# A decoder block on eight cores: the first stage re-timed so that each step of a block has a turn of its own

## The chip, the cores and the metric

One Trainium2 chip; the program runs on all 8 cores, two cores for each of the 4 sequences of the batch. The time is device microseconds of the slowest core. A core has TensorE (PE; its weight loads are PEld), VectorE (DVE), ScalarE (ACT), GpSimd (POOL), SyncE (SP) and 16 DMA engines. There is no traffic between cores.

## The reference, cut to what matters

```python
u = rmsnorm(h, pre_norm_g[l])
proj = u @ w_in[l]
(cq, ckv, k_pe_raw, z_mla, fq, fk, fv, f_logit, z_fox, gate_a, gate_b) = jnp.split(proj, split_idx, axis=-1)
q = rmsnorm(cq, mla_q_norm_g[l]) @ w_uq[l]          # 16 heads of 64 + 32
kv = rmsnorm(ckv, mla_kv_norm_g[l]) @ w_ukv[l]      # 16 heads of 64 + 64
k_m = concat([k_nope, rope(k_pe_raw, pos)])         # and q_m the same way
o_mla = causal_block_attention(q_m, k_m, v_mla, MLA_SCALE)
y_mla = (o_mla * silu(z_mla)) @ w_br_mla[l]
cum = cumsum(log_sigmoid(f_logit + fox_forget_b[l]))
o_fox = causal_block_attention(fq, fk, fv, FOX_SCALE, cum)
y_fox = (o_fox * silu(z_fox)) @ w_br_fox[l]
mixed = (sigmoid(gate_a) * y_mla + sigmoid(gate_b) * y_fox) @ w_out[l]
h = h + rmsnorm(mixed, post_norm_g[l])
```

`h` is 16 meta tokens followed by 4096 real ones, 1024 wide; there are 16 heads in each of the two attention branches.

## The kernel before

A core keeps all tokens of its sequence that it needs as 33 blocks of 128 (`NB`), and owns every second one of them as queries (`own(blk)`: 2, 4, ... 32). There are three stages. The first one, which the change rewrites, turns every block of `x` into `uT` (normalised, transposed, bf16, kept in SBUF) and into its latent vectors. The second, the attention, is 16 units (8 head pairs for each branch) of 72 score groups each. Between the groups it has the projections of the units to come, which a planner (`attention_plan`) spreads by a budget of TensorE columns. The third is the branch and output projections.

In the first stage every block `b` goes through these steps, and the text uses these letters:

- **S(b)**: ScalarE squares and sums `x` (L751). **M(b)**: GpSimd adds epsilon and takes the power -1/2 (L1129, L1131).
- **X(b)**: VectorE multiplies `x` by that and by the gain, into `xn` (L872, two buffers). **T(b)**: TensorE transposes it, 8 matmuls (L527). **U(b)**: ScalarE copies the result to `uT` (L719, 128x1024).
- **L(b)**: TensorE makes the latents from `uT`, 8 matmuls of 432 columns for an own block and of 176 for another (L494, two PSUM banks). **Q(b)**: ScalarE squares and sums them (L769 for own blocks only, L770). **R(b)**: GpSimd takes their power (L1137, L1139).
- **A(b)**: VectorE scales them into `LT` (L910 for own blocks only, L911) and copies the last 48 columns (L832). **C(b)**: TensorE transposes them (L505), and VectorE copies that to `cqnT` and `ckvnT` (L832).

For every four blocks GpSimd also computes the rotary part of the keys (`pool_rope`), TensorE transposes it (L519) and VectorE copies it. From turn 14 on some turns also hold an early projection of the first attention unit: k, v, q and z of key classes 0 to 2 (L559, L563, L567, L553), copied out by ScalarE (k, half of q, the tanh of z) or VectorE.

All engines walk the same loop `for i in range(TURNS)`, each with its own steps of turn `i` in a fixed order, and semaphores between engines. Before the change, turn `i` holds on ScalarE S(i), an early copy, Q(i-2), U(i-1); on GpSimd M(i), R(i-2); on VectorE X(i-1), an early copy, A(i-3), the copies of C(i-5); on TensorE L(i-2), C(i-4), T(i-1), an early projection. A blocked step holds up everything behind it on its engine. SyncE issues the loads of `x`, five buffers deep, and the small saves and loads of the rotary rows. The 14 steps of `vector_angles` (VectorE, the rotary angles) run five ahead of the loop and two a turn in turns 1 to 5. `pool_ones` fills the columns of ones beside the values.

## Time and profile before

| | us |
|---|---|
| median of 3 runs (2025.70 to 2231.64) | 2026.08 |
| the profiled execution: time | 2027.68 |
| its span on the slowest core (core 5) | 2026.6 |
| spans of the eight cores | 2020.1 to 2026.6 |
| PE busy | 1867.0 (92%) |
| ACT busy | 1338.7 (66%) |
| DVE busy | 921.4 (45%) |
| POOL busy | 463.5 (23%) |

The span is the time from the first to the last instruction of the slowest core. The shares are averages over three stages with different limits: in the page's 40 slices of 50.7 us, PE is busy 2, 6, 6 and 6 tenths in the first four and 9 or 8 tenths in all others. The first score group starts at 167.93 us; what lies before that is the stage that the change rewrites. In a row of a timeline, "idle before <-X" is how long the engine had stood still and which instruction ended that.

### The profile page before, as it was taken

What the parts mean: (1) busy time and instruction counts of PE and PEld (TensorE: products, weight loads), DVE (VectorE), ACT (ScalarE), POOL (GpSimd) and SP (SyncE); (2) the same over time, 40 slices, a digit from 0 to 9 for tenths busy, and PEclk for the clock granted to TensorE, in tenths of its full rate; (3) what the DMA queues carried; (4) which work ended last, traced back from release to release, by engine and by line L of the source; (5) the groups of instructions that cost most, each with busy time, mean ns of one, the idle gap of its engine ahead of it and who ended that gap; (6) DMA issues with size and microseconds to landing.
All of it is one profiled execution on the core that took longest, in us unless ns stands there. A gap on an engine that the chain in (4) does not pass through costs nothing.

```text
span 2026.6 us, 34438 instructions; the slowest of 8 cores (2020.1 to 2026.6 us)
## 1 busy us (share of the span) xinstructions
PE 1867.0 (92%) x11239; PEld 949.9 (47%) x11239; DVE 921.4 (45%) x1523; ACT 1338.7 (66%) x1569; POOL 463.5 (23%) x735
## 2 busy tenths in 40 slices
PE   2666999999999999999999999999999998899998
PEld 1443544454445444544544454445445544444443
DVE  4575435543643364447344643554365332221127
ACT  3684677777777787778777777777777785511123
POOL 4574112111221122111111211211121111112432
PEclk9797999999999999999999999999999998999999
DMA  5542001100110010010001000110010022055318
GB/s 153 147 131 38 24 4 30 17 7 6 27 18 6 6 27 17 6 27 9 15 9 24 13 14 6 27 20 7 6 27 8 6 89 37 3 138 105 51 25 288
DMA packets 47085, 82.07 MB, mean 40 GB/s; under 512 B 10816, under 2 KB 24640, under 8 KB 46720
## 3 DMA queue, kind: packets, MB, share of 16 engines
q1 hardware_dynamic: 32016, 56.43, 8.9%
q0 software_dynamic: 14896, 23.43, 7.4%
...
## 4 chain that ended last, share of the span: by engine, by line
PE 77%; DVE 9%; issue 5%; ACT 4%; DMA 3%; POOL 2%; SPq 0%; DVEq 0%; ACTq 0%; POOLq 0%
PE ST L624 20%; PE OP L641 19%; PE PJ L578 6%; PE PJ L573 5%; PE PJ L553 5%; DVE REGM L832 3%; PE PJ L582 3%; PE OP L686 2%; PE ST L688 2%; PE PJ L688 2%; PE ST L686 2%; PE PJ L494 2%; ACT PTR L799 2%; DVE SM L969 1%; DVE SM L973 1%
## 5 line engine op out<-in xcount | busy, mean ns | idle before, releaser
L799 ACT ACTIVATE PTR<-ST 128x1024 bf16<-128x1024 f32 x1152 | 1149.4, 1024 | 401.3 <-PE ST L624 382.9
L832 DVE CAST REGF<-PJ 64x512 bf16<-64x512 f32 (+2 forms) x280 | 183.3, 655 | 459.1 <-PE PJ L573 187.7
L641 PE MATMUL OP<-PTR,REGF 128*128 128x512 bf16 (+3 forms) x1344 | 343.9, 348 | 11.2 <-POOL PTR L1212 8.7
L624 PE MATMUL ST<-REGM 128*128 128x512 bf16 (+3 forms) x1344 | 346.0, 351 | 8.4 <-ACT PTR L799 7.4
L624 PE MATMUL ST<-REGF 68*128 68x512 bf16 (+3 forms) x1344 | 344.4, 348 | 4.2 <-ACT PTR L799 0.9
L641 PE MATMUL OP<-PTR,REGM 128*128 128x512 bf16 (+3 forms) x1344 | 344.8, 350 | 2.3 <-DVE SM L977 2.3
L1212 POOL TENSOR_SCALAR_AFFINE_SELECT PTR<-PTR 128x128 bf16<-128x128 bf16 (+1 forms) x256 | 104.1, 407 | 756.8 <-ACT PTR L799 751.5
L641 PEld LDWEIGHTS OP<-PTR,REGF 128*128 128x128 bf16 x1344 | 123.9, 97 | 140.1 <-issue 19.1
L641 PEld LDWEIGHTS OP<-PTR,REGM 128*128 128x128 bf16 x1344 | 125.2, 98 | 130.1 <-issue 11.4
L624 PEld LDWEIGHTS ST<-REGF 68*128 68x128 bf16 x1344 | 117.5, 97 | 131.6 <-issue 42.3
L624 PEld LDWEIGHTS ST<-REGM 128*128 128x128 bf16 x1344 | 115.4, 98 | 126.5 <-issue 48.0
L832 DVE CAST REGM<-PJ 64x512 bf16<-64x512 f32 (+3 forms) x253 | 162.9, 653 | 22.5 <-PE PJ L567 14.1
L578 PEld LDWEIGHTS PJ<-WT,uT 128*128 128x128 bf16 x2112 | 131.0, 98 | 36.4
L578 PE MATMUL PJ<-WT,uT 128*128 128x128 bf16 x2112 | 144.8, 219 | 0.0
L1246 POOL TENSOR_TENSOR SM<-SM,REGM 64x512 bf16<-64x512 f32 x64 | 73.7, 1151 | 280.2 <-DVE SM L977 280.2
L573 PE MATMUL PJ<-uT,WT 128*128 128x512 bf16 (+1 forms) x576 | 137.2, 361 | 0.1
L553 PE MATMUL PJ<-uT,WT 128*128 128x512 bf16 x488 | 128.5, 379 | 8.8 <-DVE REGM L832 8.8
L1246 POOL TENSOR_TENSOR SM<-SM,REGF 64x512 bf16<-64x512 f32 x64 | 73.7, 1151 | 245.8 <-DVE SM L977 216.5
L969 DVE STREAM_TRANSPOSE SM<-OP 64x512 f32<-64x512 f32 x128 | 91.3, 713 | 55.0 <-PE OP L641 52.9
L973 DVE STREAM_TRANSPOSE SM<-R 64x512 f32<-64x512 f32 x128 | 90.4, 706 | 13.5
L977 DVE TENSOR_TENSOR SM<-OP,SM 64x512 f32<-64x512 f32 x128 | 88.2, 689 | 17.8 <-DVE SM L973 11.1
L494 PE MATMUL PJ<-REGF,uT 128*128 128x176 bf16 (+1 forms) x264 | 51.3, 351 | 46.6 <-ACT uT L719 34.0
(168 smaller groups left out, 1628.5 us busy)
## 6 DMA issues: line engine op xcount, KB each, us to landing
...
```

The source lines that it names most:

```text
L494: t = te.matmul(PJX[b][:, c0:432], lhsT=uT[:, c, blk * 128:(blk + 1) * 128], rhs=WL[:, c, c0:432], start=(c == 0), stop=(c == 7))
L553: t = te.matmul(out, lhsT=(WZM if p.mla else WF["z"])[:, c, :], rhs=urhs(c, p.i), start=(c == 0), stop=(c == 7))
L573: t = te.matmul(out[:, 0:tn], lhsT=WF["k"][:, c, :], rhs=uT[:, c, t0:t0 + tn], start=(c == 0), stop=(c == 7))
L578: t = te.matmul(out[:, j * 128:(j + 1) * 128], lhsT=uT[:, cc, blk * 128:(blk + 1) * 128], rhs=WF["v"][:, cc, :], start=(cc == 0), stop=(cc ...
L624: t = te.matmul(ST[s][:, bank, at:at + n], lhsT=key_block(G, blk)[0:rows, :], rhs=query_tile(G)[0:rows, G.M * 512 + off:(G.M + 1) * 512], ...
L641: t = te.matmul(OP[G.slot_o][:, off:512], lhsT=value_block(G, blk), rhs=PT[G.n % 4][:, c0:c0 + n], start=(G.first and j == 0), stop=(G.las ...
L799: ae.activation(out=PT[it.n % 4], in_=ST[it.n % 2][:, :, :].rearrange("p a b -> p (a b)"), func=AF.Exp, scale=float(MLA_SCALE if it.mla el ...
L832: ve.tensor_copy(out=out, in_=in_).then_inc(*dve_done.up(*event))
L969: ve.transpose(out=RT[drow, :], in_=OP[G.slot_o][drow, :]).then_inc(*dve_done.up(("rt0",) + key))
L973: ve.transpose(out=RT[drow, :].rearrange("p (b c) -> p b c", c=32), in_=R16[drow, :].unsqueeze(2).broadcast_to([64, 16, 32])).then_inc(*dv ...
L1212: ge.affine_select(out=p, in_=p, pattern=[[0, len(at)], [1, 128]], compare_op=ALU.is_ge, fill=0.0, base=0, channel_multiplier=-1).then_inc ...
L1246: ge.tensor_tensor(out=OGS[slot][orow, :], in0=TMP[orow, :], in1=(SZM if it.mla else SZF)[orow, tok], op=ALU.mult).then_inc(*pool_done.up( ...
```

## The change

- Every step that stood in the same turn as the step that feeds it, through another engine, moves one turn later: Q and R from `i-2` to `i-3`, A from `i-3` to `i-4`, C from `i-4` to `i-5`, its copies from `i-5` to `i-6`. T(i-1) now stands ahead of C and L on TensorE, and A ahead of X on VectorE. The loop has 40 turns instead of 39.
- The turns are entries of the plan. 37 of them (0 to 36) stand ahead of the attention; turns 37, 38 and 39 stand behind the first, second and third score group, and these three groups take no other filler. The waits of the first four exponentials are added for the tiles that they overwrite.
- ScalarE's queue, instead of SyncE's, loads the four constants and the two latent gains. `x` of block 0 is then SyncE's first transfer. A four-element ScalarE activation ahead of S(0) uses the same table.
- `vector_angles` runs three steps a turn in turns 1 to 5, none ahead. `pool_ones` of the first tile moves from turn 3 to turn 0 and, for both tiles, is a multiply for the first two blocks and a memset for the rest. GpSimd's loads of the first latent and gate weights move from turn 1 to turn 4.
- The first half of each early q, which ScalarE copied, is now copied by VectorE. Early projections start one turn later, and those of class 2 take two items in turns 31 and 32.

The diff, cut to its core:

```diff
-TURNS = NB + 6
-kps_turn = {b0 + n + 4: r for r, (b0, n) in enumerate(RUNS)}
+TURNS = NB + 7
+JOIN = NB + 3
+KPS_TURN = {b0 + n + 5: r for r, (b0, n) in enumerate(RUNS)}
...
-            early[8 * c + 14 + e] = proj(*it, early=True)
+            turn = (15 + e, 23 + e, 31 + (e // 2 if e < 4 else e - 2))[c]
+            early.setdefault(turn, []).append(proj(*it, early=True))
...
+    for i in range(JOIN + 1):
+        plan.append(("turn", i))
+    turn = JOIN + 1
...
+                if turn < TURNS:
+                    plan.append(("turn", turn))
+                    turn += 1
...
-        by_act = p.pair == 0 and p.mla and p.c < 3 and (p.kind == "k" or p.kind == "q" and u == p.uses[0][0])
+        by_act = p.pair == 0 and p.mla and p.c < 3 and p.kind == "k"
...
+    def tensor_turn(i, freed, made):
...
+        if 0 <= i - 1 < NB:
+            blk = i - 1
+            qt.wait_ge(dve_done, ("xn", blk))
...
+            for c in range(8):
+                t = te.transpose(out=pjv[:, c, :], in_=xn[blk % 2][:, c * 128:(c + 1) * 128], identity=ident_bf[:, :])
+            t.then_inc(*pe_done.up(("ut", blk)))
+        if 0 <= i - 5 < NB:
+            blk = i - 5
+            qt.wait_ge(dve_done, ("lat", blk))
...
+        if 0 <= i - 2 < NB:
+            blk = i - 2
...
+            qt.wait_ge(act_done, ("ut", blk))
+            if blk >= 2:
+                qt.wait_ge(dve_done, ("lat", blk - 2))
...
+            t.then_inc(*pe_done.up(("lat", blk)))
...
+    def scalar_turn(i):
+        if i == 0:
+            for k, (dst, src, n) in enumerate([(invf_b, invf, 16), (fb_b, fb, 16)]):
+                ae.dma_start(out=dst[:, :], in_=src.broadcast_to([128, n])).then_inc(*consts_in.up(k, 16))
+            ae.dma_start(out=pos_t[:, :], in_=posv[:, :]).then_inc(*consts_in.up("pos", 16))
+            ae.dma_start(out=valid_t[:, :], in_=validv[:, :]).then_inc(*consts_in.up("all", 16))
+            ae.dma_start(out=gq_b, in_=gq.broadcast_to([128, 256])).then_inc(*gains_in.up("gq", 16))
+            ae.dma_start(out=gkv_b, in_=gkv.broadcast_to([128, 128])).then_inc(*gains_in.up("all", 16))
+            qa.wait_ge(consts_made, "all")
+            ae.activation(out=sqj[:, 0:4], in_=mhalf[:, :], func=AF.Square).then_inc(*act_done.up("first"))
+        if i < NB:
+            qa.wait_ge(x_in[i % 5], i)
+            qa.wait_ge(act_done, ("sq", i - 1) if i else "first")
+            if i >= 4:
+                qa.wait_ge(act_done, ("lsq", i - 4))
+            ae.activation(out=sqj, in_=xs[i % 5], func=AF.Square, scale=1.0 / 32.0, accum_out=stat[:, i * 8:i * 8 + 1]).then_inc(*act_done.up(("sq", i)))
...
+        if 0 <= i - 3 < NB:
+            blk = i - 3
...
+            qa.wait_ge(pe_done, ("lat", blk))
...
+                elif it.n == 3:
+                    qa.wait_ge(dve_done, ("lat", NB - 1))
+                    qa.wait_ge(pe_done, ("kps", 8))
+                else:
+                    qa.wait_ge(act_done, ("lsq", NB - 1))
...
-    def vector_preamble(sz):
-        for step in range(5):
-            vector_angles(step)
...
+    def vector_turn(i, sz):
+        if 0 <= i - 4 < NB:
+            vector_latent(i - 4)
+        if 0 <= i - 1 < NB:
+            blk = i - 1
...
+            qv.wait_ge(pool_done, ("rs", blk))
...
+        if 1 <= i <= 5:
+            for step in range(3 * i - 3, min(3 * i, 14)):
+                vector_angles(step)
...
-        ge.tensor_scalar(out=tile[:, b0:b1, 64:128], in0=valid_t[:, b0:b1].unsqueeze(2).broadcast_to([128, b1 - b0, 64]), scalar1=2.0, scalar2=None,
-                         op0=ALU.mult).then_inc(*pool_done.up(event))
+
+        for k, (c0, c1) in enumerate([(b0, min(b1, 2)), (max(b0, 2), b1)]):
+            if c0 >= c1:
+                continue
+            if k:
+                ge.memset(tile[:, c0:c1, 64:128], 2.0).then_inc(*pool_done.up(event))
+            else:
+                ge.tensor_scalar(out=tile[:, c0:c1, 64:128], in0=valid_t[:, c0:c1].unsqueeze(2).broadcast_to([128, c1 - c0, 64]), scalar1=2.0, scalar2=None,
+                                 op0=ALU.mult).then_inc(*pool_done.up((event, 0)))
 
...
+    def pool_turn(i):
+        if i == 0:
+            qg.wait_ge(consts_made, "all")
+            qg.wait_ge(consts_in, "all")
+            pool_ones(VM, 0, NB, "vones_m")
...
+        if 0 <= i - 3 < NB:
+            blk = i - 3
...
+            qg.wait_ge(act_done, ("lsq", blk))
...
+        if i + 1 in KPS_TURN:
+            pool_rope(KPS_TURN[i + 1])
+        if i == 4:
+            pool_latent_weights(0)
+            pool_gate_weights(0)
...
-        for k, (dst, src, n) in enumerate([(invf_b, invf, 16), (fb_b, fb, 16)]):
-            se.dma_start(out=dst[:, :], in_=src.broadcast_to([128, n])).then_inc(*consts_in.up(k, 16))
-        se.dma_start(out=pos_t[:, :], in_=posv[:, :]).then_inc(*consts_in.up("pos", 16))
-        se.dma_start(out=valid_t[:, :], in_=validv[:, :]).then_inc(*consts_in.up("all", 16))
         for i in range(TURNS + 4):
             if i == 1:
                 se.dma_start(out=gpre_b, in_=gpre.broadcast_to([128, D])).then_inc(*gpre_in.up("all", 16))
-                se.dma_start(out=gq_b, in_=gq.broadcast_to([128, 256])).then_inc(*gains_in.up("gq", 16))
-                se.dma_start(out=gkv_b, in_=gkv.broadcast_to([128, 128])).then_inc(*gains_in.up("all", 16))
```

TensorE in the middle of the first stage (blocks 23 to 26). L527 is T, L494 is L (128x432 an own block, 128x176 another), L505 is C. Before:

```order
L527 MATMUL ST<-ident_bf,REGF 128x128 x8
L494 MATMUL PJ<-REGF,uT 128x176 x8
L505 MATMUL OP<-ident_bf,REGF 128x128
L527 MATMUL ST<-ident_bf,REGF 128x128 x8
L494 MATMUL PJ<-REGF,uT 128x432 x8
L505 MATMUL OP<-ident_bf,REGF 128x128 x3
```

Now, with T as L503, C as L514 and L as L525:

```order
L503 MATMUL ST<-ident_bf,REGF 128x128 x8
L514 MATMUL OP<-ident_bf,REGF 128x128
L525 MATMUL PJ<-REGF,uT 128x432 x8
L503 MATMUL ST<-ident_bf,REGF 128x128 x8
L514 MATMUL OP<-ident_bf,REGF 128x128 x3
L525 MATMUL PJ<-REGF,uT 128x176 x8
```

Before, L of a block is the next thing on the engine after T of that block; now T of the following block stands between them, so that ScalarE's U has that time.

VectorE in the same stage. Before, X (L872) opens the turn and A (L910 for an own block, L911, then the copy to WT) follows, with the copies of C (to REGM) last:

```order
L872 SCALAR_TENSOR_TENSOR REGF<-REGF,stat 128x1024
L910 SCALAR_TENSOR_TENSOR REGF<-PJ,stat,PTR 128x256
L911 SCALAR_TENSOR_TENSOR REGF<-PJ,stat,REGF 128x128
L832 COPY WT<-PJ 128x48
L832 COPY REGM<-OP 128x128
```

Now, with A as L932, L933 and L855 and X as L894:

```order
L932 SCALAR_TENSOR_TENSOR REGF<-PJ,stat,PTR 128x256
L933 SCALAR_TENSOR_TENSOR REGF<-PJ,stat,REGF 128x128
L855 COPY WT<-PJ 128x48
L894 SCALAR_TENSOR_TENSOR REGF<-REGF,stat 128x1024
L855 COPY REGM<-OP 128x128
```

A now stands ahead of X, which therefore also waits for what A waits for.

TensorE at the end of the stage. Before, the last turns (L567 and L553 are the q and z projections, L519 the rotary transposes) all stand ahead of the first score group (L624):

```order
L567 MATMUL ST<-REGM,WT 128x512 x4
L505 MATMUL OP<-ident_bf,REGF 128x128
L553 MATMUL ST<-uT,WT 128x512 x8
L505 MATMUL OP<-ident_bf,REGF 128x128 x3
L519 MATMUL OP<-ident_bf,PTR 128x128
L519 MATMUL OP<-ident_bf,PTR 32x128
L624 MATMUL ST<-REGM 128x512 x2
L559 MATMUL PJ<-REGM,WT 128x512
L624 MATMUL ST<-REGM 128x512 x2
```

Now (q L579, z L565, rotary transposes L541, scores L636):

```order
L579 MATMUL ST<-REGM,WT 128x512 x4
L514 MATMUL OP<-ident_bf,REGF 128x128
L525 MATMUL PJ<-REGF,uT 128x432 x8
L565 MATMUL ST<-uT,WT 128x512 x8
L514 MATMUL OP<-ident_bf,REGF 128x128 x4
L636 MATMUL ST<-REGM 128x512 x2
L514 MATMUL OP<-ident_bf,REGF 128x128 x3
L541 MATMUL OP<-ident_bf,PTR 128x128
L636 MATMUL ST<-REGM 128x512 x2
L541 MATMUL OP<-ident_bf,PTR 32x128
L636 MATMUL ST<-REGM 128x512 x2
```

The last C and the last two rotary transposes now stand behind the first and the second score group.

## Rows read from the trace of the kernel before

**Rows 1.** Windows: length, busy us (count) of PE, PEld, DVE, ACT, POOL, clock, DMA.

```profile
45.00:79.40 34.40, 24.67 (x133) 16.18 (x134) 17.33 (x42) 19.32 (x44) 19.07 (x39) 0.50 0.55 124
79.40:154.70 75.30, 45.00 (x428) 30.32 (x426) 50.45 (x117) 62.65 (x145) 55.27 (x102) 1.00 0.46 143
```

**Rows 2.** Timeline of PE (start, length): T(0), T(6), T(11), T(32), first scores.

```profile
19.48 1.01 PE L527 MATMUL ST<-ident_bf,REGF 128*128 128x128 bf16 x8 [19.48 <-DVE REGF L872]
54.33 1.06 PE L527 MATMUL ST<-ident_bf,REGF 128*128 128x128 bf16 x8
...
79.46 0.78 PE L527 MATMUL ST<-ident_bf,REGF 128*128 128x128 bf16 x8
155.82 1.06 PE L527 MATMUL ST<-ident_bf,REGF 128*128 128x128 bf16 x8
167.93 0.60 PE L624 MATMUL ST<-REGM 128*128 128x512 bf16 x2
```

**Rows 3.** Timelines of PE and ACT, two turns at full clock: L, U, S, L, T, U, L.

```profile
98.81 1.62 PE L494 MATMUL PJ<-REGF,uT 128*128 128x432 bf16 x8 [1.31 <-DVE SM L832]
101.20 1.02 ACT L719 ACTIVATE uT<-ST 128x1024 bf16<-128x1024 bf16 x1
102.11 1.07 ACT L751 ACTIVATE PTR<-REGF 128x1024 bf16<-128x1024 f32 x1
102.48 0.77 PE L494 MATMUL PJ<-REGF,uT 128*128 128x176 bf16 x8 [1.22 <-ACT uT L719]
103.14 0.61 PE L527 MATMUL ST<-ident_bf,REGF 128*128 128x128 bf16 x8
103.85 1.02 ACT L719 ACTIVATE uT<-ST 128x1024 bf16<-128x1024 bf16 x1
105.13 1.62 PE L494 MATMUL PJ<-REGF,uT 128*128 128x432 bf16 x8 [1.32 <-ACT uT L719]
```

**Rows 4.** Waits of ACT: engine line <- releaser: us in total, times, longest.

```profile
ACT L751 <- DMA REGF<-xl: 14.0, 1, 14.0
ACT PTR L751 <- DMA REGF<-xl: 6.6, 1, 6.6
```

**Rows 5.** The chain that ended last (start, length): what GpSimd held up.

```profile
25.91 3.58 DMA WT<-w_uq
36.86 5.59 POOL REGM L1103
```

**Rows 6.** Timeline of POOL: power of M, both of R, and the next M.

```profile
97.32 0.56 POOL L1131 TENSOR_TENSOR stat<-stat,mhalf 128x1 f32<-128x1 f32 x1
97.96 0.22 POOL L1137 TENSOR_SCALAR stat<-stat 128x1 f32<-128x1 f32 x1
98.33 0.56 POOL L1139 TENSOR_TENSOR stat<-stat,mhalf 128x1 f32<-128x1 f32 x1
103.42 0.22 POOL L1129 TENSOR_SCALAR stat<-stat 128x1 f32<-128x1 f32 x1 [0.30 <-ACT PTR L751]
```

**Rows 7.** Timelines of DVE and POOL: a power under an X, and A behind it.

```profile
142.38 1.27 DVE L872 SCALAR_TENSOR_TENSOR REGF<-REGF,stat 128x1024 bf16<-128x1024 f32 x1
142.50 1.58 POOL L1139 TENSOR_TENSOR stat<-stat,mhalf 128x1 f32<-128x1 f32 x1
144.25 0.35 DVE L911 SCALAR_TENSOR_TENSOR REGF<-PJ,stat,REGF 128x128 bf16<-128x128 f32 x1 [0.59 <-POOL stat L1139]
144.63 0.21 DVE L832 COPY REGM<-OP 128x128 bf16<-128x128 bf16 x1
```

**Rows 8.** Timeline of DVE: A of an own block, and what follows it.

```profile
97.36 0.48 DVE L910 SCALAR_TENSOR_TENSOR REGF<-PJ,stat,PTR 128x256 bf16<-128x256 f32 x1 [1.12 <-PE ST L527]
98.13 0.41 DVE L832 COPY REGM<-OP 128x256 bf16<-128x256 bf16 x2
```

**Rows 9.** Timelines of DVE and PE: X to T, and L, at half clock.

```profile
43.70 1.28 DVE L872 SCALAR_TENSOR_TENSOR REGF<-REGF,stat 128x1024 bf16<-128x1024 f32 x1 [0.58 <-POOL stat L1131]
45.13 1.01 PE L527 MATMUL ST<-ident_bf,REGF 128*128 128x128 bf16 x8 [0.42 <-DVE REGF L872]
47.52 3.04 PE L494 MATMUL PJ<-REGF,uT 128*128 128x432 bf16 x8 [1.38 <-ACT uT L719]
```

**Rows 10.** Timeline of DVE: the first step of the angles.

```profile
12.91 0.71 DVE L841 TENSOR_TENSOR SM<-pos_t,invf_b 128x528 f32<-128x528 f32 x1 [12.91 <-DMA valid_t<-validv]
```

More of the change, by code:

```diff
@@ L253, in attention_plan @@
                     items += held
+                if turn < TURNS:
+                    continue
                 budget = -(-total * done // work) - placed
@@ L472, in build_program @@
     for turn in sorted(early):
-        proj_end[early[turn].kind, True, 0] = early[turn].uses[-1][0]
+        for p in early[turn]:
+            proj_end[p.kind, True, 0] = p.uses[-1][0]
     for what, it in plan:
@@ L662, in tensor_attention @@
         for what, it in plan:
-            if what == "part" and it.proj.kind == "branch":
+            if what == "turn":
+                tensor_turn(it, freed, made)
+            elif what == "part" and it.proj.kind == "branch":
                 tensor_early_branch(it, freed)
@@ L728, in scalar_proj @@
                 scalar_copy(KM[h][0:64, t0:t0 + tn], out[64 * h:64 * h + 64, 0:tn], ("proj", u) if h else ("proj0", u))
-        elif p.kind == "q":
-            qa.wait_ge(proj_done, u)
-            for h in range(2):
-                scalar_copy(QXM[h][0:64, p.i * 512:(p.i + 1) * 512], out[64 * h:64 * h + 64, :], ("proj", u) if h else ("proj0", u))
         elif p.kind == "z":
@@ L778, in scalar_attention @@
     def scalar_attention():
         for what, it in plan:
-            if what == "proj" and it.kind == "z":
+            if what == "turn":
+                scalar_turn(it)
+            elif what == "proj" and it.kind == "z":
                 scalar_gate(it)
@@ new lines, in vector_turn @@
+    def vector_turn(i, sz):
+        if 0 <= i - 4 < NB:
+            vector_latent(i - 4)
+        if 0 <= i - 1 < NB:
+            blk = i - 1
+            qv.wait_ge(x_in[blk % 5], blk)
+            qv.wait_ge(gpre_in, "all")
+            qv.wait_ge(pool_done, ("rs", blk))
+            if blk >= 2:
+                qv.wait_ge(pe_done, ("ut", blk - 2))
+            ve.scalar_tensor_tensor(out=xn[blk % 2], in0=xs[blk % 5], scalar=stat[:, blk * 8 + 2:blk * 8 + 3], in1=gpre_b,
+                                    op0=ALU.mult, op1=ALU.mult).then_inc(*dve_done.up(("xn", blk)))
+        if 1 <= i <= 5:
+            for step in range(3 * i - 3, min(3 * i, 14)):
+                vector_angles(step)
+        if i == 7:
+            qv.wait_ge(act_done, "table")
+            vector_copy(CS4, CST[:, 1:NB, :].rearrange("p (m two) f -> p m two f", two=2)[:, :, 1, :], "cs4")
+        if 0 <= i - 6 < NB:
+            blk = i - 6
+            tp = OP[blk % 2][:, :].bitcast(BF16)
+            qv.wait_ge(pe_done, ("c", blk))
+            if i - 1 in KPS_TURN:
+                qv.wait_ge(pe_done, ("kps", KPS_TURN[i - 1]))
+            if own(blk):
+                m = (blk - 2) // 2
+                vector_copy(cqnT[:, :, m * 128:(m + 1) * 128], tp[:, 0:256].rearrange("p (c t) -> p c t", c=2), ("c0", blk))
+            vector_copy(ckvnT[:, blk * 128:(blk + 1) * 128], tp[:, 256:384], ("c", blk))
+        if i - 1 in KPS_TURN:
+            r = KPS_TURN[i - 1]
+            n = RUNS[r][1]
+            qv.wait_ge(pe_done, ("kps", r))
+            if r >= 2:
+                qv.wait_ge(kp_saved[r % 2], r - 2)
+            vector_copy(KPS[r % 2][0:32 * n, :], OP[(i - 6) % 2][:, :].bitcast(BF16)[0:32 * n, 512:640], ("kps", r))
+        for p in early.get(i - 1, []):
+            if p.kind != "k":
+                vector_proj(p, sz)
@@ L985, in vector_attention @@
         for what, it in plan:
-            if what == "proj" and it.kind == "branch":
+            if what == "turn":
+                vector_turn(it, sz)
+            elif what == "proj" and it.kind == "branch":
                 k = it.i
@@ L1216, in pool_attention @@
         for what, it in plan:
-            if what == "weights" and it < 8:
+            if what == "turn":
+                pool_turn(it)
+            elif what == "weights" and it < 8:
                 pool_weights(it)
@@ L1280, in pool_program @@
         pool_consts()
-        pool_preamble()
         pool_attention()
```

250 lines of the change are left out of this document (85 added, 165 removed).

## The prediction

> **What bounds the kernel now.** I read the page first. From the fifth slice on TensorE is busy 8 or 9 tenths, and the change leaves that work alone; the first four slices are the only place with room. So I cut the stage at its own marks [rows 2]: T(0) at 19.48, T(6) at 54.33, T(11) at 79.46, T(32) at 155.82, first scores at 167.93. That is 34.9 us for the first six turns, 101.5 for the next 26, and 12.1 from the last T to the first scores. The first scores come 8% into a span of 2026.6 us, so even an end 20 us earlier would be 1% of the time.
>
> The 26 turns have two paces. From T(6) to T(11) a turn takes 25.1/5 = 5.03 us with TensorE granted 0.50 of its clock, its lower level; from T(11) to T(32) it takes 76.4/21 = 3.64 us, nearly all of it at 1.00 [rows 1, 2]. At full clock no engine is full: of 75.3 us, ACT is busy 62.7, POOL 55.3, DVE 50.5, PE 45.0 [rows 1]. So a cycle of waits sets the pace, and [rows 3] show it: L waits for U of its block, U for T, T stands behind the L before it. From L to L that is 3.67 us (98.81 to 102.48) for an own block and 2.65 (102.48 to 105.13) for another, 3.16 on average; the rotary part and late X add the rest of 3.64.
>
> The first six turns are disturbed one by one: ScalarE waits 14.0 us for x of block 0 and 6.6 for the next [rows 4], and GpSimd holds everybody up with 3.58 us for the weights it loads in turn 1 and 5.59 for the ones in turn 3 [rows 5].
>
> **The pace of the changed turns.** The change breaks the cycle of [rows 3]: with T ahead of L, ScalarE's U runs beside L. What is left must be found in the new order, and VectorE has A ahead of X. A(i-2) in turn i+2 needs R(i-2), which GpSimd does in turn i+1 behind M(i+1), which needs S(i+1), which stands on ScalarE behind U(i-1). And X(i+1), behind A(i-2), feeds T(i+1) and U(i+1). That is a cycle over two turns. Its steps, start to start:
>
> - U to S 0.91 (101.20 to 102.11), S to M 1.31 (102.11 to 103.42) [rows 3, 6];
> - first to second operation of M 0.37, taken as in R; power of M to R 0.64; first to second of R 0.37; the power 0.56 [rows 6];
> - power to A 0.17 (142.50 + 1.58 to 144.25); A of a block not owned 0.38 [rows 7], of an own block 0.77 [rows 8];
> - X to T 1.43 [rows 9]; T to U 0.71 [rows 3].
>
> The sum is 6.85 us for other blocks and 7.24 for own blocks, so 3.62 us a turn at least. The dependence is in the code; nothing can make turns shorter than that.
>
> There is a surcharge. The power under an X took 1.58 us instead of 0.56 [rows 6, 7]: GpSimd stood for most of it until X was over. Counted from U(i-1), M starts at 2.22; X of the block between, half a period away, runs from 3.62 - 2.14 = 1.48 to 2.76. It therefore covers M's start by 0.54, and as a longer period moves it later by half of what it adds, the surcharge lies between 0.5 and 1.1 for a cycle. I take 0.7: 7.94 for two turns, 3.97 a turn. The rotary turns and the early copies, now also all of q on VectorE, find gaps in this; I give them 0.13. **Full clock: 4.1 us a turn, bounds 3.65 and 4.4**, against 3.64 now.
>
> At the lower clock T takes 1.01 instead of 0.61 and an own L 3.04 instead of 1.62 [rows 3, 9]. The first lies on the cycle, the second only partly. Bounds are 4.3 (T alone added to 4.1) and the 5.03 of now; I take 4.5. How many turns run so is open. Now it is 5 of 26 and a few beyond; as TensorE has 45.0 us of work in 75.3 [rows 1] and its turn gets longer, I take 10. The 26 turns then take 16 x 4.1 + 10 x 4.5 = 110.6 us: **9.1 us more** than now.
>
> **The first six turns.** Taken singly, with bounds. x of block 0 is SyncE's first transfer, and x of block 1 no longer stands behind six small ones: up to the 6.6 of [rows 4] and a part of the 14.0, down to nothing; I take 6. The ones: most of the 5.59 becomes a memset in turn 0, under the wait for x; I take 5, bounds 2 and 6. The wait of 3.58 moves from turn 1 to turn 4, where nothing hides it either: 0. The angles: 5 of 14 steps, 0.8 us each by the 0.71 of [rows 10] with its gap, leave a time in which VectorE waited and enter turns 1 to 5: up to 4 us more, but half of it in gaps: +2. Those turns also get the short new order instead of L, T, U in a row, at the lower clock for the last: 2 less. Sum **-11 us**, bounds -4 and -17.
>
> **The end of the stage.** Before, five turns of work (34 to 38) stand between T(32) and the first scores, 12.1 us. Now three (34 to 36) do; the rest goes between score groups, where TensorE has it in 3 transposes and 2 more. By proportion 12.1 becomes 7.3: **-4.8 us**, bounds 0 (the early z, which waits for VectorE's copies of q, is what is late) and -8. The moved turns add the second rotary chain behind the scores, and ScalarE's waits there; its cover is the score groups of keys already in place. The three groups without filler have their filler placed right behind: 0.
>
> **Edits at nothing.** The one exponential-free activation ahead of S(0) and ScalarE's six DMA issues run while x is on its way; without that cover they would cost about 4 us. q's first copies leave ScalarE, which is not full. The shorter ones of the second tile end on GpSimd beside score groups.
>
> **The sum.** 9.1 - 11 - 4.8 = -6.7 us on the profiled execution's own 2027.7: 2021.0. It stands 1.6 us above the median of the runs shown, so the forecast is **2019 us** where the runs have 2026.1.
>
> **Rivals.**
>
> *The turns do become independent* and the fullest engine sets them. That is ScalarE: 62.7 us in 20.7 turns, 3.0 a turn, 79 us for 26 turns, 22.6 less than now. With the other two terms: 2026.1 - 22.6 - 15.8 = 1988 us. For it: ScalarE loses three q copies and is the engine nearest to full. Against it: the two-turn cycle of 3.62 us stands in the code. Chance 0.07.
>
> *X and GpSimd's powers find a phase in which they miss each other.* Then 3.7 a turn, 96.2 for 26, 5.3 less; with -15.8, 2005 us. For it: in [rows 6] two powers at 0.56 stand beside X free. Against it: in [rows 7] they meet. Chance 0.17.
>
> *Slower: TensorE stays at its lower clock through the stage.* Place: every wait for X. TensorE's work in a turn, about 45.0/20.7 = 2.2 us, is spread over 4.1 instead of 3.64, in fewer and longer pauses. At 4.9 a turn the 26 turns take 127.4, 25.9 more, and with -15.8 the time is 2036. It decides from (101.5 + 15.8)/26 = 4.51 us a turn on. For it: it was low from 45.0 to 79.4 at 24.7 of 34.4 us busy, though that is more than the 45.0 of 75.3 at which it stayed high [rows 1]. Against it: the first scores end it in any case. Chance 0.15. The Trainium skill, "TensorE: Matmul & The Clock Gate", Part 1, says that the throttled state is the default and that activity releases it. By that rule a stage with longer pauses would sink towards this rival; of the two rows, the low stretch was the busier one, so the trace neither needs the rule nor refutes it.
>
> *The start gains nothing.* The same bytes come over the same 16 engines; x of block 0 and 1 land as before, and only the ones are saved: -5 instead of -11, 2025 us. For it: w_lat, x and the gain are all asked for in the first 6 us. Against it: SyncE's six small transfers do stand ahead of x. Chance 0.08. The Trainium skill, "DMA: Bandwidth & Descriptors", "Issuing engines are not separate DMA queues", states that transfers interleave on the same engines whoever issued them, so that another issuing engine saves only its own issue time. By it this rival is what would happen, apart from the order of x and the small loads.
>
> My own forecast keeps 0.53. The range reaches from the missed phases to the lower clock: **2003 to 2035**. A measurement of this kernel can tell about 2%, 40 us, from no change. Faster by more needs the first rival and a start at its bound: 0.03. Slower by more has no mechanism of that size in a stage of 168 us: 0.01. Within: 0.96.
>
> **What would show it.** In the changed profile: T(0) some 3 us earlier and T(6) near 43; from there 4.0 to 4.5 us from T to T, with X behind A and A behind GpSimd's second power, which is what DVE's wait before A should name; powers of 1.5 us under X; ScalarE with more idle time before U than now; granted clock at 0.5 in more than a fifth of the turns; first scores near 161. From the first scores to the end the span should be as now, 1858.7 us, within 3. The prediction is wrong if T to T is below 3.6 us, if A is not what X waits behind, or if the last part changes.

## The result and the profile after

The changed kernel is **slower by 0.6%**: its time is 1.0059 times that of the kernel before, 95% interval 1.0045 to 1.0073, which is 12 us. The forecast was 2019 us, 0.3% faster, with a range to 2035; 2026.1 x 1.0059 is 2038. The prediction is wrong in sign and the time lies outside its range.

The profiled execution has its slowest core (7) at a span of 2037.2 us. Single cores differ by up to 9 us, so the marks below are **medians over the eight cores** of one profiled execution (T(n) is TensorE's transpose of block n; "4th" is the start of the fourth score group). Core 5, from which the prediction took its marks [rows 2], was slow in the early turns: its T(6) is at 54.33, the median at 51.5. Its 5.03 us a turn from T(6) to T(11) is 4.10 by the medians, and its 3.64 from there on is 3.83.

| | T(0) | T(6) | T(32) | first scores | 4th | end | us a turn |
|---|---|---|---|---|---|---|---|
| before | 19.4 | 51.5 | 152.4 | 164.5 | 169.3 | 2021.6 | 3.88 |
| after | 23.2 | 50.7 | 163.4 | 171.5 | 180.5 | 2032.5 | 4.33 |

So the first six turns gain 0.8 us, the 26 turns to T(32) lose 11.8, the end of the stage from T(32) to the fourth score group (16.9, now 17.1) loses 0.2, and the rest, 1852.3 and 1852.0, is 0.3 shorter. That adds up to the 10.9 us between the ends. T(0), forecast some 3 us earlier, comes 3.8 later.

**The start.** GpSimd's timeline on core 7, with start, duration, engine, line, operation, tiles and what ended the idle time before it:

```profile
4.25 0.10 POOL L1123 MEMSET mhalf<- 128x4 f32 x1
20.47 0.58 POOL L1133 TENSOR_SCALAR REGM<-valid_t 128x128 bf16<-128x128 f32 x1 [16.13 <-DMA valid_t<-validv]
20.98 1.76 POOL L1131 MEMSET REGM<- 128x1984 bf16 x1
22.83 0.23 POOL L1161 TENSOR_SCALAR stat<-stat 128x1 f32<-128x1 f32 x1
```

ScalarE's on the same core:

```profile
2.46 1.01 ACTq L757 DMA_DIRECT2D valid_t<-validv  x1
8.16 1.06 ACT L767 ACTIVATE PTR<-REGF 128x1024 bf16<-128x1024 f32 x1
17.64 1.06 ACT L767 ACTIVATE PTR<-REGF 128x1024 bf16<-128x1024 f32 x1 [8.34 <-DMA REGF<-xl]
```

The same S(1) in the kernel before, on the same core:

```profile
21.96 1.06 ACT L751 ACTIVATE PTR<-REGF 128x1024 bf16<-128x1024 f32 x1 [5.48 <-DMA REGF<-xl]
```

and the loads that were asked for in the changed kernel's first 40 us (KB each, us to landing):

```profile
REGF<-gpre SPq DMA_DIRECT2D x1, 512.0 KB, 8.5
pos_t<-posv ACTq DMA_DIRECT2D x1, 16.5 KB, 14.9
valid_t<-validv ACTq DMA_DIRECT2D x1, 16.5 KB, 17.8
```

x of blocks 0 and 1 came early, as forecast: by the medians S(0) starts at 7.0 instead of 15.5 and S(1) at 16.7 instead of 21.0. But on this core M(0) starts at 22.83, because ahead of it GpSimd stood 16.13 us for a load of 16.5 KB. That load was asked for at 2.46 and landed 17.8 us later. Core 7 is the worst of the eight: the median is 15.8 us (15.4 to 17.8), and 10.4 in the kernel before.

**Turn 4.** GpSimd's and then TensorE's timeline on core 7:

```profile
43.08 0.40 POOL L1216 TENSOR_SCALAR WT<-WT 128x64 bf16<-128x64 bf16 x1 [3.22 <-DMA WT<-w_uq]
```
```profile
41.71 0.82 PE L525 MATMUL PJ<-REGF,uT 128*128 128x176 bf16 x8
49.01 1.01 PE L503 MATMUL ST<-ident_bf,REGF 128*128 128x128 bf16 x8 [6.47 <-DVE REGM L855]
```

TensorE is idle for 6.47 us before T(5). GpSimd's wait of 3.22 us for the weights, moved from turn 1 to turn 4, ends in that time; run 7 tells how much of the idle time comes from it.

**The 26 turns.** Waits on core 7 from 60 to 170 us (us in total, times, longest), then VectorE's and GpSimd's timelines:

```profile
PE ST L503 <- DVE REGF L894: 34.8, 12, 4.3
DVE REGF L932 <- POOL stat L1171: 25.4, 12, 3.9
DVE REGF L933 <- POOL stat L1171: 12.5, 9, 2.8
POOL stat L1169 <- ACT PTR L787: 9.6, 9, 3.2
```
```profile
97.28 0.48 DVE L932 SCALAR_TENSOR_TENSOR REGF<-PJ,stat,PTR 128x256 bf16<-128x256 f32 x1 [3.58 <-POOL stat L1171]
97.94 0.20 DVE L855 COPY WT<-PJ 128x48 f32<-128x48 f32 x1
98.05 1.27 DVE L894 SCALAR_TENSOR_TENSOR REGF<-REGF,stat 128x1024 bf16<-128x1024 f32 x1
```
```profile
96.39 0.72 POOL L1171 TENSOR_TENSOR stat<-stat,mhalf 128x2 f32<-128x2 f32 x1
98.32 1.43 POOL L1163 TENSOR_TENSOR stat<-stat,mhalf 128x1 f32<-128x1 f32 x1
```

This is the cycle of the prediction, link by link: T waits for X (L894), X stands behind A (L932), A waits for GpSimd's second power (L1171), and GpSimd's first (L1163) takes 1.43 us when it falls under an X, 0.57 when it doesn't (0.56 and 1.58 in [rows 6, 7]).

Over blocks 8 to 31 on all eight cores (188 passes of the cycle) it takes 8.58 us on average from an X to the X two turns on, 4.29 a turn. Its links, start to start, with what the prediction put down for each (the mean of own and other blocks, without the surcharge):

| link | forecast | measured |
|---|---|---|
| U to S | 0.91 | 0.92 |
| S to M | 1.31 | 1.51 |
| M, first to second operation | 0.37 | 0.61 |
| power of M to R | 0.64 | 1.03 |
| R, first to second operation | 0.37 | 0.44 |
| power of R to A | 0.73 | 0.96 |
| A to X | 0.58 | 0.57 |
| X to T | 1.43 | 1.57 |
| T to U | 0.71 | 0.97 |

**The end of the stage**, TensorE on core 7:

```profile
174.11 0.59 PE L636 MATMUL ST<-REGM 128*128 128x512 bf16 x2 [1.40 <-DVE REGM L945]
176.45 0.33 PE L514 MATMUL OP<-ident_bf,REGF 128*128 128x128 bf16 x3 [1.74 <-DVE REGM L855]
181.19 0.58 PE L575 MATMUL PJ<-WT,REGM 128*128 128x128 bf16 x4 [1.23 <-DVE REGM L855]
183.01 1.06 PE L636 MATMUL ST<-REGM 128*128 128x512 bf16 x2
```

The same stretch in busy time (PE, PEld, DVE, ACT, POOL), granted clock, DMA share and GB/s:

```profile
174.10:183.00 8.90, 4.39 (x21) 1.73 (x22) 5.32 (x15) 4.36 (x4) 7.55 (x17) 0.74 0.09 11
```

The first scores come 8.1 us behind T(32) instead of 12.1, and then the fourth group comes 8.9 us behind the first instead of 4.8: the moved turns wait there for VectorE.

### The profile page after: what moved, and what is told of

It is laid out like the page before. It is cut to its first block, busy times and chain, and to the rows that moved or that the text cites. A ratio compares the mean times of both kernels' runs of the same rounds, so it can differ in the third digit from the quotient of the medians.

```text
span 2037.2 us, 34323 instructions; the slowest of 8 cores (2028.2 to 2037.2 us)
## 1 busy us (share of the span) xinstructions
PE 1870.6 (92%) x11239; PEld 950.4 (47%) x11239; DVE 919.3 (45%) x1529; ACT 1336.9 (66%) x1564; POOL 458.0 (22%) x737
## 3 DMA queue, kind: packets, MB, share of 16 engines
q8 instruction: 96, 1.57, 0.3%
## 4 chain that ended last, share of the span: by engine, by line
PE 76%; DVE 10%; issue 5%; ACT 3%; DMA 3%; POOL 3%; DVEq 0%; ACTq 0%; POOLq 0%; SPq 0%
PE ST L636 20%; PE OP L653 19%; PE PJ L590 6%; PE PJ L585 5%; PE PJ L565 5%; DVE REGM L855 3%; PE PJ L594 3%; PE PJ L702 2%; PE OP L700 2%; PE ST L702 2%; PE ST L700 2%; ACT PTR L823 2%; PE PJ L525 1%; DVE SM L991 1%; DVE SM L995 1%
## 5 line engine op out<-in xcount | busy, mean ns | idle before, releaser
L855 DVE CAST REGF<-PJ 64x512 bf16<-64x512 f32 (+2 forms) x280 | 183.2, 654 | 460.7 <-PE PJ L585 188.8
L636 PE MATMUL ST<-REGM 128*128 128x512 bf16 (+3 forms) x1344 | 345.8, 351 | 8.2 <-ACT PTR L823 5.6
L636 PE MATMUL ST<-REGF 68*128 68x512 bf16 (+3 forms) x1344 | 344.4, 348 | 4.1 <-ACT PTR L823 1.0
L653 PEld LDWEIGHTS OP<-PTR,REGM 128*128 128x128 bf16 x1344 | 125.3, 98 | 130.5 <-issue 11.8
L636 PEld LDWEIGHTS ST<-REGF 68*128 68x128 bf16 x1344 | 117.4, 97 | 131.0 <-issue 42.1
L636 PEld LDWEIGHTS ST<-REGM 128*128 128x128 bf16 x1344 | 115.5, 98 | 125.9 <-issue 48.2
L855 DVE CAST REGM<-PJ 64x512 bf16<-64x512 f32 (+3 forms) x253 | 162.9, 653 | 22.4 <-PE PJ L579 14.2
L565 PE MATMUL PJ<-uT,WT 128*128 128x512 bf16 x488 | 128.5, 379 | 8.9 <-DVE REGM L855 8.9
L503 PE MATMUL ST<-ident_bf,REGF 128*128 128x128 bf16 x264 | 26.1, 257 | 80.7 <-DVE REGF L894 69.7
L999 DVE TENSOR_TENSOR SM<-OP,SM 64x512 f32<-64x512 f32 x128 | 88.1, 688 | 17.8 <-DVE SM L995 11.1
```

What stands on the lines that cost most here:

```text
L565: t = te.matmul(out, lhsT=(WZM if p.mla else WF["z"])[:, c, :], rhs=urhs(c, p.i), start=(c == 0), stop=(c == 7))
L636: t = te.matmul(ST[s][:, bank, at:at + n], lhsT=key_block(G, blk)[0:rows, :], rhs=query_tile(G)[0:rows, G.M * 512 + off:(G.M + 1) * 512], ...
L653: t = te.matmul(OP[G.slot_o][:, off:512], lhsT=value_block(G, blk), rhs=PT[G.n % 4][:, c0:c0 + n], start=(G.first and j == 0), stop=(G.las ...
L855: ve.tensor_copy(out=out, in_=in_).then_inc(*dve_done.up(*event))
L999: ve.tensor_tensor(out=TMP[orow, :], in0=OP[G.slot_o][orow, :], in1=RT[drow, :], op=ALU.mult).then_inc(*dve_done.up(("norm",) + key))
```

## The experiments

Marks are medians over the cores; "ratio" is to the kernel before, with its 95% interval. Two theories run through them. **Mine**: the start fell on the position of the ones and the order of the small loads, and the pace on A ahead of X. **The rival**: the start is held by the bytes of x, gain and weights whoever asks, and the pace by TensorE's clock or the number of steps.

**1. The ones late.**

```diff
 def pool_turn(i):
-    if i == 0: qg.wait_ge(consts_in, "all"); pool_ones(VM, 0, NB, "vones_m")
+    if i == 10: qg.wait_ge(consts_in, "all"); pool_ones(VM, 0, NB, "vones_m")
```

> The changed kernel with one edit: GpSimd's ones for the MLA values, and its wait for the constants, move from turn 0 to turn 10. Theory: T(0) came late (25.3 us against 19.5) because GpSimd stood 16.1 us for the validity column, which ScalarE's queue had asked for at 2.5 us and which landed 17.8 us later, with M(0) behind it. Then T(0) falls to 14 to 16 us (gain vector landed at 10, x of block 1 before 17.6), and 5 to 9 us of the total go. Rival: the start is held by the bytes of x and the gain, so T(0) moves by under 1 us and the time by under 2 us. Turns from T(6) on stay at 4.3 us.

T(0) 11.0, T(6) 46.8, end 2029.5, ratio 1.0038 (1.0023 to 1.0052). T(0) is 12 us earlier, at 11.0 where 14 to 16 was expected, but T(6) only 3.9, and the end 3.0 where 5 to 9 were expected. VectorE's timeline on core 0 says who took the rest, the same validity at the head of the angles:

```profile
20.79 0.71 DVE L864 TENSOR_TENSOR SM<-pos_t,invf_b 128x528 f32<-128x528 f32 x1 [9.82 <-DMA valid_t<-validv]
```

**2. X ahead of A**, in the changed kernel.

```diff
 def vector_turn(i, sz):
-    if 0 <= i - 4 < NB: vector_latent(i - 4)
     ve.scalar_tensor_tensor(out=xn[blk % 2], in0=xs[blk % 5], scalar=stat[:, blk * 8 + 2:blk * 8 + 3], in1=gpre_b,
+    if 0 <= i - 4 < NB: vector_latent(i - 4)
```

> The changed kernel with one edit: on VectorE X(i-1) stands ahead of A(i-4) again. Theory: the pace of 4.3 to 4.4 us a turn is the two-turn cycle U, S, M, R, A, X, T; without R and A in it the cycle is about 5.2 us, 2.6 a turn, so T(6) to T(32) falls from 113 us to about 85 to 95 (3.3 to 3.6 a turn, ScalarE's 3.0 being the floor), and the time falls by 18 to 28 us, below the kernel before. Rival: the pace is set by TensorE's lower clock and GpSimd's powers under X; then T(6) to T(32) stays above 105 us and the time falls by under 8 us.

T(6) 49.9, T(32) 146.6, 3.72 us a turn, end 2022.0, ratio 0.9988 (0.9977 to 0.9998). One swap of two steps on one engine takes 16 us out of the 26 turns, more than the change had put in. So A ahead of X is shown as what set the pace. But the theory's sizes (85 to 95 us for these turns, 18 to 28 for the time) were too large: the turns take 96.7 and the time falls by 10.5. At the fourth score group 14.9 us of the gain are there, and 4.4 of them are lost behind it, which no run looked into. Waits on core 0, 60 to 150 us:

```profile
PE ST L503 <- DVE REGF L892: 14.8, 12, 2.2
PE PJ L525 <- DVE WT L855: 10.3, 12, 1.3
DVE REGF L932 <- POOL stat L1171: 7.1, 8, 1.1
```

On the same core A's wait (L932) for GpSimd was 27.1 us in the changed kernel and T's for X 33.8 (25.4 and 34.8 on core 7, shown above). In their place L waits for A (10.3), which frees the bank. On GpSimd the long power is now the second, which nothing on X's path waits for:

```profile
92.87 0.57 POOL L1163 TENSOR_TENSOR stat<-stat,mhalf 128x1 f32<-128x1 f32 x1
93.89 1.63 POOL L1171 TENSOR_TENSOR stat<-stat,mhalf 128x1 f32<-128x1 f32 x1
```

The Trainium skill, "SBUF — State Buffer", "SBUF: two separate sides", says that GpSimd and a VectorE operation with two SBUF inputs take turns on a shared port pair, one blocked for the whole of the other. The rows agree: 1.43 to 1.63 us under an X of 1.27, 0.57 beside it.

**3. No joint turns**: all 40 ahead of the scores.

```diff
-JOIN = NB + 3
+JOIN = TURNS - 1
```

> The changed kernel with all 40 turns ahead of the first score group (the last three no longer between groups). Theory: the three turns between groups only move their waits behind the first scores: before, the fourth score group starts 4.8 us behind the first, in the changed kernel 8.9 us. Then the first scores come 3 to 5 us later, the fourth group comes 3 to 5 us sooner behind them, and the time changes by under 2 us either way. Rival: the overlap saves what its three turns last, and undoing it costs 4 to 6 us.

First scores 177.7, fourth group 183.0, end 2035.3, ratio 1.0062 (1.0041 to 1.0082). From T(32) to the fourth group it is 17.6 us with no joint turns and 17.1 with three. Interleaving moves the waits and hides half a microsecond of them; the ratio can't tell it from the 1.0059 of the changed kernel.

**4. The old order with T ahead of L**, in the kernel before.

```diff
         for i in range(TURNS):
+            if 0 <= i - 1 < NB:          # T(i-1), its whole branch
             if 0 <= i - 2 < NB:          # L(i-2)
             if 0 <= i - 4 < NB:          # C(i-4)
-            if 0 <= i - 1 < NB:          # T(i-1)
```

> The kernel before with one edit: on TensorE T(i-1) stands first in its turn, ahead of L(i-2) and C(i-4). Theory: the cycle L, T, U, L of 3.16 us is broken by this alone; X stands ahead of A in this kernel, so the long cycle does not appear. Q(i-2) however still waits for L(i-2) of the same turn, with T(i-1) ahead of it. I expect 3.2 to 3.5 us a turn from T(6) to T(32) and a time 8 to 15 us below the kernel before. Rival: the pace of 3.9 us is set by the chain through GpSimd and Q, so T ahead of L changes nothing (under 3 us) or costs up to 5.

T(6) 51.8, T(32) 166.5, 4.41 us a turn, end 2036.0; its timed runs gave no ratio, so this rests on one profiled execution. My theory that T ahead of L is a gain by itself fell. Waits on core 5, 60 to 160 us:

```profile
ACT PTR L769 <- PE PJ L503: 34.2, 12, 3.9
PE ST L492 <- DVE REGF L872: 27.7, 15, 2.7
POOL stat L1137 <- ACT PTR L770: 27.4, 17, 3.6
```

ScalarE's Q(i-2) waits for L(i-2), now behind T(i-1), and U and the next S stand behind Q: the cycle is X, T, L, Q, U, S, M, X. So T forward alone costs 14 us in these turns. From the waits I conclude that it needs Q a turn later; the old order with these two moves alone was not run. The changed kernel and run 2 show that the moves together pay only with X ahead of A.

**5. The constants asked for by SyncE**, ahead of x(0), and the gains behind it.

```diff
-            ae.dma_start(out=valid_t[:, :], in_=validv[:, :]).then_inc(*consts_in.up("all", 16))
+        se.dma_start(out=valid_t[:, :], in_=validv[:, :]).then_inc(*consts_in.up("all", 16))
```

> The changed kernel with the four constants and the two gains asked for by SyncE again, the constants ahead of x(0) as in the kernel before. It tells which half of my term for the start fell. If the late validity (17.8 us on ScalarE's queue) is what kept T(0) back, it now lands near 13, the ones start then, T(0) is near 17 and T(6) some 4 us earlier than the 50.7 of the changed kernel. If instead a load lands by its bytes and the other traffic, whoever asks (w_lat, x and the gain are all under way), the validity lands where it did, T(0) stays at 23 and nothing changes. If x(0) and x(1) are what suffers from six loads ahead of them, T(1) and T(2) come later by up to 6 us and T(6) stays at 50 or later.

T(0) 18.7, T(6) 50.0, end 2032.5, ratio 1.0041 (1.0026 to 1.0055). GpSimd on core 0:

```profile
13.27 0.58 POOL L1127 TENSOR_SCALAR REGM<-valid_t 128x128 bf16<-128x128 f32 x1 [8.93 <-DMA valid_t<-validv]
```

and on the same core of the changed kernel:

```profile
18.50 0.58 POOL L1133 TENSOR_SCALAR REGM<-valid_t 128x128 bf16<-128x128 f32 x1 [14.15 <-DMA valid_t<-validv]
```

The validity is there at 13.3 instead of 18.5 with the same bytes under way, so its place in the queues decides it, and T(0) comes 4.5 us earlier: that much is the first case. But x of block 1 now comes behind the constants and gains, by the medians at 22.0 instead of 16.7, and T(6) gains only 0.7, as in the third. The order of the queue gives to one load what it takes from another.

**6. No clump of filler** (the three groups take their share of it).

```diff
-                if turn < TURNS:
-                    continue
```

> The changed kernel, but the three score groups between which the last turns stand get their share of filler (projections, values) like every other, so no clump stands ahead of the fourth. My theory: the 4.1 us by which first score group to fourth grew are the waits of the last turns' own chain and of the copies behind the clump, about half each; then the fourth group comes 2 us earlier than 9.0 behind the first and the span is 1 to 2 us shorter. Rival: the filler is work that TensorE has to do in any case, so that placed among the three groups it costs them what it saves at the fourth: 0. Rival: among the turns the filler stands behind copies that VectorE and ScalarE do late, and it becomes 1 to 3 us longer.

First scores 172.4, fourth 180.7: 8.3 us instead of 9.0. Ratio 1.0046 (1.0033 to 1.0058), end 2033.3. The clump is 0.7 us of the 4.2; the other 3.5 are left to the waits of the moved turns. "Half each" is wrong.

**7. The sign flip in turn 9**, the load still in turn 4.

```diff
+        if i == 9: pool_flip(0)          # wms_in wait and the flip
-        qg.wait_ge(wms_in, (pair, 1))    # and the flip, in pool_latent_weights
```

> The changed kernel, but GpSimd flips the signs of the first rotary weights in turn 9 and not right behind their load in turn 4, so it does not stand there until the load has landed. My prediction costed this wait at 0 when it moved from turn 1 to turn 4. If that is wrong, the idle 6.4 us of TensorE before T(5) shrink to about 3, T(6) comes 2.5 to 4 us earlier than 50.7 (median of the cores) and the span by as much: 2029. If the wait is hidden by others, as costed, T(6) stays within 1 us and the ratio at 1.006. A third way: it blocks the cycle only where x has come early, and here ones and validity have used up that room.

T(5) moves from 47.9 to 43.7 on core 0, T(6) from 50.7 to 47.3, end 2029.5. That is in the expected 2.5 to 4 us. TensorE's idle time before T(5) on core 0 falls from 7.71 us to 2.88, so the weights' wait was the larger part of it and not all. The ratio 1.0051 (1.0033 to 1.007) can't tell it from 1.0059.

**8. The ones late, and the angles waiting for positions alone.**

```diff
-            ae.dma_start(out=valid_t[:, :], in_=validv[:, :]).then_inc(*consts_in.up("all", 16))
+            ae.dma_start(out=valid_t[:, :], in_=validv[:, :]).then_inc(*valid_in.up("all", 16))
-            qg.wait_ge(consts_in, "all")     # ahead of pool_ones
+            qg.wait_ge(valid_in, "all")
```

> The changed kernel with the ones in turn 10 (as in the first edit) and the angles waiting for the positions alone, VectorE's A still ahead of X. In the first edit VectorE stood 9.8 us for the validity ahead of the angles, X(1) behind them started at 23.0 and T(1) at 24.5, though x(1) had landed at 17.3. If that wait is what ate the 12 us which T(0) gained, T(1) comes near 21.4, as in the best version, and T(6) 2 to 3 us earlier than 46.8, span near 2027. If the positions land only one or two us ahead of the validity on the same queue, 1 us or nothing.

T(6) 45.2 against 46.8 of run 1, end 2028.2, ratio 1.0027 (1.0016 to 1.0038). T(1) comes at 20.9 on core 0 instead of 24.5; the positions land at 17.2. T(6) keeps 1.6 of these 3.6 us; the angles and the wait of turn 4 still lie in between.

**9. The first two edits together.**

> The changed kernel with both edits at once: the ones and their wait for the validity in turn 10, and X ahead of A on VectorE. If the two gains are independent, as I hold: 3 us of the first plus 10.5 of the second, so a profiled span of about 2019 against 2032.5 of the changed kernel (medians over cores), T(0) near 11, T(6) near 46.5, 3.75 us from T to T, ratio to the kernel before near 0.997. Rival: with X no longer behind A, the early turns gain more than in the first edit alone, since there A and the angles were what X stood behind; then T(6) near 43 and a span near 2016. Rival on the other side: the start gives nothing at this pace, span 2022.

T(6) 44.5, 3.73 us a turn, end 2015.9, ratio **0.9959 (0.9945 to 0.9974)**. The end is the first rival's figure, 3 us more than the sum of the single gains. But T(6) is only 2.3 us earlier than in run 1, where the rival wanted some 4, so its mechanism is borne out in part. Behind the fourth score group 3.3 us are lost, where run 2 lost 4.4.

**10. All four edits** (1, 2, 7 and 8).

> Both edits at once, and two more at the start: the angles wait for positions alone (the validity has a semaphore of its own, awaited by the ones in turn 10), and the sign flip of the first rotary weights stands in turn 9 instead of right behind their load in turn 4. If the waits of the first six turns are what is left of the lost start: VectorE no longer stands 9.8 us before the angles, T(2) comes up to 5 us earlier, and the idle 6.5 us of TensorE around T(5) go. Then T(6) is near 39 to 42, and the span 4 to 7 us shorter than with both edits, near 2014, ratio near 0.994. Rival: x(1), which landed at 17.3, and the next blocks of x set these turns; then T(6) is at 44 or later and the gain is 0 to 2 us.

T(0) 11.9, T(6) 40.7, T(32) 139.0, end **2011.6**, ratio **0.9946 (0.9931 to 0.9961)**: faster than both kernels, as expected, by 11 us than the one before. What is left at the start is ScalarE's wait for x of block 1 (core 0):

```profile
17.56 1.06 ACT L768 ACTIVATE PTR<-REGF 128x1024 bf16<-128x1024 f32 x1 [8.03 <-DMA REGF<-xl]
```

**11. The latent weights behind M(0)**, in version 10.

```diff
 def pool_consts():
-    ge.dma_start(out=WL, in_=w_lat.rearrange("p (c n) -> p c n", c=8)).then_inc(*wl_in.up("all", 16))
 def pool_turn(i):
+    if i == 0: ge.dma_start(out=WL, in_=w_lat.rearrange("p (c n) -> p c n", c=8)).then_inc(*wl_in.up("all", 16))
```

> The best version so far with the latent weights asked for by GpSimd behind M(0), not as its first instruction. In it ScalarE stands 8.0 us for x of block 1, which lands at 17.5; 864 KB of these weights, asked for at 1.6, share the engines with it. If the bytes decide who lands when, x(1) lands 3 to 5 us earlier, T(1) comes near 17.5 instead of 21.4, and T(6) and the span follow by 2 to 4 us: 2008. The weights are needed by the first L, near T(1) + 2. Rival: the weights then land near 24 to 28, L(0) waits for them, and what x gained is lost: span 2011 to 2014. Rival: x(1) is held by the broadcast of the gain that stands ahead of it on SyncE's queue, and nothing moves.

End 2011.8, ratio 0.995 (0.9937 to 0.9964): nothing. The mechanism is there. On core 0 x(1) comes at 13.80, 3.8 us earlier, and T(1) at 17.62. Then the rival takes it all back, TensorE at L(0), with T(2) behind it:

```profile
27.51 1.33 PE L526 MATMUL PJ<-REGF,uT 128*128 128x176 bf16 x8 [8.88 <-DMA REGF<-w_lat]
```

**12. The old order with the start's edits**: in the kernel before, the ones in turn 10 in their old form (one operation), the flip in turn 9.

> The kernel before with two of the start's edits: the ones in turn 10 instead of 3, the sign flip in turn 9 instead of turn 1. It tells whether the new order of the turns is needed for what the best version gains. Its T(6) stood at 51.5 (median of the cores), with 5.6 us of GpSimd for the ones and 3.6 for the weights in the chain. If these add up, T(6) comes 6 to 9 us earlier and the span is near 2014, ratio 0.9965: then the old order with these two edits is as good as the new with X first, and the new order brings only the difference to 0.9946. Rival: x(1) and x(2), which ScalarE waited for, cover the weights' wait in turn 1, so only the ones count: 4 to 5 us. From T(6) on the pace stays 3.88.

T(6) 43.8, but T(11) 69.9 (72.0 before) and end 2022.0, ratio 0.9998 (0.9989 to 1.0007). The ones, moved, stop the stage where they now stand; GpSimd and VectorE on core 0:

```profile
59.16 5.59 POOL L1103 TENSOR_SCALAR REGM<-valid_t 128x2112 bf16<-128x2112 f32 x1
```
```profile
65.94 1.29 DVE L872 SCALAR_TENSOR_TENSOR REGF<-REGF,stat 128x1024 bf16<-128x1024 f32 x1 [5.40 <-POOL stat L1131]
```

**13. The same with the ones in the changed kernel's short form**, 0.56 and 1.75 us.

> The kernel before with the ones in the changed kernel's short form (0.56 and 1.75 us instead of 5.59) in turn 10, and the sign flip in turn 9. The run before this one had the same edits with the long form: its T(6) came 7.7 us earlier, and turn 10 gave back 5.4 of it. With the short form 3.3 us of that stay: span near 2018.5 (median of the cores) against 2021.6 of the kernel before, ratio near 0.998. If that holds, the new order with X first is worth the other 7 us of the best version's 2011.6. Rival: the old order has slack in turn 10 for 2.3 us but not for 5.6, then all 7 us stay, span 2014, ratio 0.9965, and the new order brings only 2 to 3. Rival: the turns up to T(11) wait for something else as well, and nothing changes: 2021.

T(6) 45.3, T(32) 148.6 (3.97 us a turn), end 2016.9, ratio 0.9985 (0.9972 to 0.9999). So three edits of the start give the old order 4.7 us. Version 10 ends 5.3 us earlier still, and the two intervals don't touch. That is what all the rest of the change is worth together with X first: 4.6 us at T(6), where the queue of the small loads and the angles differ too, and 5.0 in the 26 turns (98.3 against 103.3), less 4.3 that are lost behind T(32). No run separates the new order from the q copies that moved to VectorE or from the joint turns in this version.

## Why the prediction was wrong

The forecast was -6.7 us and +10.9 came, a miss of 17.6: 10.2 of it in the first six turns, 2.7 in the 26 turns, 5.0 at the end of the stage, less the 0.3 behind it.

- **The first six turns, -11 us with bounds -4 and -17: -0.8.** This is the step that failed. x came about as early as was put down for it (6 us): S(0) by 8.5 us and S(1) by 4.3. What failed are the two waits that the change moved. "The ones: most of the 5.59 becomes a memset in turn 0, under the wait for x" looked at the operation and not at the wait ahead of it: the validity, moved to ScalarE's queue, landed at 18.2 (median; 20.3 on core 7), long after x of block 0. Taking the ones out of turn 0 gave 12 us at T(0) and 3.9 at T(6) (run 1). And "the wait of 3.58 moves from turn 1 to turn 4: 0" was costed against the sum of the old waits, not by what the cycle of turn 4 lacks: it cost 3.4 (run 7). The angles, +2, hid a second wait for the same load, 1.6 at T(6) (run 8). Added to the 0.8, these three make 9.7, and in version 10, which has all these edits and X first, T(6) comes 10.8 us before that of the kernel before.
- **The rival "the start gains nothing"** had the right place, but not what happened: by it x lands as before and the ones are saved, 2025 us. In fact x came early and the ones cost. Its rule is that of the Trainium skill, "DMA: Bandwidth & Descriptors", "Issuing engines are not separate DMA queues", by which loads interleave whoever asks. The landings show that the place in the queues still matters. With the same time of asking (2.45 and 2.46) the validity took 10.4 us on SyncE's queue ahead of x, and 15.8 on ScalarE's beside x (medians), and 10.7 with the queue changed back (run 5). Another section of that page, "Queues, rings and completion order", says that an engine takes packets from its queues in turn, so a small load on a second queue shares with what is on the first. The later landing fits that; the runs don't show the packets' turns themselves.
- **The 26 turns, +9.1: +11.8.** The cycle, its links, and VectorE's wait before A for the second power are there, and run 2 shows that A ahead of X sets the pace. 110.6 us was forecast and 112.7 came. The sizes agree in part by luck. GpSimd's own links are 0.70 us longer than in [rows 6], which is the 0.7 taken for the surcharge, but only 38 of the 188 first powers are long ones, and a part is GpSimd's wait for Q, which the prediction left out (9.6 us in total on core 7). S to M, R to A, X to T and T to U are 0.83 longer for two turns, where 0.26 was given to the rotary part and the early copies. S to M is 2.0 to 2.3 instead of 1.3 in every fourth turn from 9 to 25; the rest is not separated.
- **The clock** was low for 78 of the 208 transposes of the eight cores, 5 to 12 of 26 on each; 10 was forecast. A pass of two turns whose transpose ran at the lower level took 8.80 us, the others 8.46, with T to U at 1.18 and 0.86. So a turn took 4.40 and 4.23 where 4.5 and 4.1 were forecast. No run changed the clock, so this is a difference between turns and not a tested cause.
- **The end, -4.8: +0.2**, outside its bounds too. "By proportion 12.1 becomes 7.3" is right up to the first scores (8.1) and wrong as a gain: what was taken out comes back between the score groups with its waits, and from the first to the fourth of them TensorE is busy for 4.39 of 8.90 us. Run 3 puts the joint turns' worth at 0.5 us, run 6 the filler's cost at 0.7.
- **The rival "TensorE stays at its lower clock"** named 2036 us, next to what came, by another mechanism: it needs 4.9 us a turn at a clock that stays low, and the clock was low in about 10 of 26 turns. "The powers find a phase" named 3.7 us a turn; that pace came only in run 2 (3.72), by the order and not by a phase.
- From first scores to the end it is 1861.0 against 1857.1, 3.9 us where 3 was the bound, one of the prediction's own signs of being wrong: part of the stage now lies there.

## What to carry to other kernels

Before a wait is moved, ask what the engine does in its new place while it waits: in an in-order engine a short operation that needs a late load costs the load's lateness, and the same operation ten turns later costs only itself, if the turn has slack. Where two engines hand work back and forth, find the steps of the cycle that goes to the next block, and let nothing stand ahead of them that waits for a third engine: the swap of X and A took out more than the whole re-timing had put in. A step moved forward by itself can make a longer cycle, as T did in run 4. And a stretch that consists of waits doesn't get shorter by being interleaved with other work; only its cycle does that.

## What the runs showed of the chip

- A load of 16.5 KB asked for at the same time took 10.4 us ahead of the loads of x on one queue and 15.8 beside them on another (medians of eight cores), with loads of 512 and 864 KB under way.
- TensorE's granted clock, at its lower level in over a third of the turns, went with 0.34 us more in a pass of two turns of 8.5, in a stage whose cycle goes mostly through VectorE, ScalarE and GpSimd.
- GpSimd's power of one column takes 0.57 us, or 1.4 to 1.6 when a VectorE operation with two SBUF inputs starts before it. Run 2 moved the long ones from the first power to the second by the order of two steps.
